# Own tokens in two column parts, the third slab in another buffer, and sums and weight scalings on GpSimd

### Which function is being tuned?

```python
h = rmsnorm(x, g_mix)
p = h @ w_in              # lru_x, lru_gate, sc_b, sc_c, sc_v, gate_lru, gate_sc
xc = causal_dwconv(lru_x, lru_conv_w) + lru_conv_b
y_lru = rg_lru(xc, lru_wa, lru_ba, lru_wx, lru_bx, lru_lambda)
y_lru = (gelu(lru_gate) * y_lru) @ lru_w_out
y_sc = (sc_b * causal_dwconv(sc_c * sc_v, sc_conv_w)) @ sc_w_out
merged = sigmoid(gate_lru) * y_lru + sigmoid(gate_sc) * y_sc
x = x + merged @ w_o
h = rmsnorm(x, g_ffn)
u = causal_dwconv(h @ ffn_w_up, ffn_conv_w)
x = x + (silu(u[..., :D_FF]) * u[..., D_FF:]) @ ffn_w_down
return rmsnorm(x, g_final)
```

### What was edited?

- The own tokens are loaded, squared, summed and scaled in two column parts, the first of 686 columns (A) and the second of 342 (B). Each part has its own row of sums (`rowA`, `rowB`). Most of B's squares are summed by GpSimd (`saccP`).
- The order of the pieces ahead of the first block becomes `HEAD`: 24 pieces, first those of columns A, of which four chase the scaled chunks, then those of B. The 48 others are spread over the units.
- Slab 0 is asked for after the thirteenth A chunk, slab 1 during the sums of B; the third slab lies in the buffer of the second token tile (`slabx`), and tile 9 waits for it.
- The squares of the first block go into two rings, and GpSimd sums the odd chunks (`waccP`); `first_sums` adds both parts on TensorE and stands ahead of chunk 8 of the first block and no longer of chunk 4.
- Six of the eight weight scalings go from VectorE to GpSimd, all ahead of the load of slab 5. The small gate weights are loaded later.

```diff
@@ -49,24 +49,28 @@
-SC = [("sc", c, p, t) for c in range(8) for p in "cvb" for t in range(3)]
-NSTART = 5
+
+
+CA = T3[2]
+ALL_SC = [("sc", c, p, t) for c in range(8) for p in "cvb" for t in range(3)]
+HEAD = [("sc", c, p, t) for c, p in ((0, "c"), (0, "v"), (0, "b"), (1, "c")) for t in range(2)]
+HEAD += [("sc", c, p, 2) for c, p in ((0, "c"), (0, "v"), (0, "b"), (1, "c"))]
+HEAD += ALL_SC[12:24]
+NCHASE = 4
+HEAD_BANK = (0, 1, 2, 3, 4, 5, 6, 0, 1, 2, 3, 7, 1, 2, 4, 5, 3, 6, 0, 7, 1, 2, 6, 7)
 def piece_plan():
-    rest = list(SC[NSTART:])
-    pre = [[rest.pop(0) for _ in range(7)], [rest.pop(0) for _ in range(5)], [rest.pop(0)]]
+    rest = list(ALL_SC[24:])
     plan = [[[], [], []] for _ in range(NU)]
-    for i in range(24):
-        for _ in range(2 if i == 14 else 1):
-            plan[i][0].append(rest.pop(0))
-        if i < 22:
+    plan[0][0].append(rest.pop(0))
+    plan[0][1] += [rest.pop(0), rest.pop(0)]
+    plan[0][2].append(rest.pop(0))
+    for i in range(1, 23):
+        plan[i][0].append(rest.pop(0))
+        for _ in range(3 if i == 5 else 0 if i in (6, 22) else 1):
             plan[i][1].append(rest.pop(0))
-        for _ in range((0, 5, 5, 9, 13, 18).count(i)):
-            plan[i][1].append(rest.pop(0))
-        if i == 0:
-            plan[i][2].append(rest.pop(0))
     assert not rest
     for w in (1, 2):
         plan[8 * w - 2][0] += [("rs", w, 0), ("rs", w, 1)]
...
@@ -74,12 +78,12 @@
         plan[NPRE - 1 + c][2].append(("lg", c, 0))
         plan[NPRE + c][0].append(("lg", c, 1))
         plan[NPRE + c][1].append(("lg", c, 2))
-    return pre, plan
-
-
-PRE, PLAN = piece_plan()
-
-PIECES = PRE[0] + PRE[1] + PRE[2] + [p for u in PLAN for s in u for p in s]
+    return plan
+
+
+PLAN = piece_plan()
+
+PIECES = HEAD + [p for u in PLAN for s in u for p in s]
 PIECE_NO = {p: n for n, p in enumerate(PIECES)}
...
@@ -193,7 +198,8 @@
 RESULT_NO = {key: n + 1 for n, (key, _) in enumerate(RESULTS)}
 SLAB_LAST = {s: n + 1 for n, (_, slabs) in enumerate(RESULTS) for s in slabs}
-SLOT = [j % 2 if j < 12 else (0, 2, 3, 1, 4, 5)[(j - 12) % NSLOT] for j in range(len(SLABS))]
+SLOT = [j if j < 3 else (j + 1) % 2 if j < 12 else (1, 2, 3, 0, 4, 5)[(j - 12) % NSLOT] for j in range(len(SLABS))]
+SLOT[2] = NSLOT
 SLOT_USE = [SLOT[:j + 1].count(SLOT[j]) for j in range(len(SLABS))]
 SLOT_BEFORE = [max([i for i in range(j) if SLOT[i] == SLOT[j]], default=None) for j in range(len(SLABS))]
...
@@ -260,15 +266,19 @@
         sb_cv = at("sb_cv", [128, WM], F32, R_D + O_SC + 4128)
         hs = [at("hs%d" % i, [128, W], F32, R_D + O_SC + 4128 * i) for i in range(2)]
-        xm_off = [R_D + 4128 * k for k in range(8)] + [R_D + O_SC + 4128 * k for k in range(2)]
+        xm_off = [R_D + O_SC + 4128 * k for k in range(2)] + [R_D + 4128 * k for k in range(8)]
         xm_off += [R_Z + 4128 * k for k in range(3)] + [R_E + 3 * SLAB + 8256 + 4128 * k for k in range(3)]
         xm = [at("xm%d" % k, [128, WM], F32, xm_off[k]) for k in range(KC)]
-        sq0 = [at("sqa%d" % i, [128, WM], F32, R_E + 3 * SLAB + 4128 * i) for i in range(2)]
+        sqA = [at("sqa%d" % i, [128, CA], F32, R_E + 3 * SLAB + 2752 * i) for i in range(2)]
+        sqB = [at("sqb%d" % i, [128, WM - CA], F32, R_E + 3 * SLAB + 1376 * i) for i in range(5)]
+        saccP = at("sacc_p", [128, WM - CA], F32, R_E + 3 * SLAB + 1376 * 5)
         sacc0 = at("sacc_m", [128, WM], F32, R_D + O_RS)
         xf = [at("xf%d" % i, [128, 1024], F32, R_D + (4096 * i if i < 8 else O_XT + 4096 * (i - 8))) for i in range(10)]
         wsq = [at("wsq%d" % i, [128, 1024], F32, R_E + 3 * SLAB + 4096 * i) for i in range(2)]
         wacc = at("wacc", [128, 1024], F32, R_D + O_RS)
+        wsqP = [at("wsqp%d" % i, [128, 1024], F32, R_E + 4 * SLAB + 4096 * i) for i in range(2)]
+        waccP = at("waccp", [128, 1024], F32, R_E + 5 * SLAB)
         wst = [at("wst%d" % i, [128, 8, 256], F32, R_Y + 32768 + 8192 * i) for i in range(2)]
         wlx = at("wlx", [128, 4, KC, 256], BF16, R_E + 2 * SLAB)
...
@@ -377,6 +392,12 @@
             if k < 2:
                 return 8 + k, 1
             return (k - 2) % 8, (k - 2) // 8 + 1
+
+        def square_of(k):
+
+            if k < 2:
+                return (wacc, waccP)[k]
+            return (wsq, wsqP)[k % 2][k // 2 % 2]
         def xT_use(m):
...
@@ -425,10 +446,35 @@
                     return 2 + GW * p[3], 2 + GW * (p[3] + 1)
                 return T3[p[3]], T3[p[3] + 1]
+            def head_waits(n):
+
+                if n in (7, 8):
+                    pe.wait_ge(scc_out, n - 6)
+                elif n in (9, 10):
+                    pe.wait_ge(cv_done, n - 8)
+                elif n == 11:
+                    pe.wait_ge(h_done, 2 * KC)
+                elif n == 12:
+                    pe.wait_ge(scc_out, 3)
+                elif n == 13:
+                    pe.wait_ge(cv_done, 3)
+                elif n in (14, 15, 16):
+                    pe.wait_ge(z_done, n - 13)
+                elif n in (17, 18, 19):
+                    pe.wait_ge(scc_out, n - 13)
+                elif n in (20, 21):
+                    pe.wait_ge(cv_done, n - 16)
+                elif n == 22:
+                    pe.wait_ge(z_done, 6)
+                elif n == 23:
+                    pe.wait_ge(scc_out, 8)
+
             def piece(p):
                 n, bk = PIECE_NO[p], piece_bank(p)
-                if n == THREE:
+                if n < len(HEAD):
+                    head_waits(n)
+                elif n == THREE:
                     pe.wait_ge(lx_copied, 8)
                 elif n >= 2:
                     name, cnt = evac_count(PIECES[n - (3 if n > THREE else 2)])
...
@@ -451,16 +497,21 @@
                 wait_slab(key)
                 wv = slab_view(key, 16)
                 for k in range(KC):
+                    if n == 2 * NCHASE:
+                        pe.wait_ge(h_done, KC + k + 1)
                     last = pe.matmul(ps[:, bk, 0:c1 - c0], lhsT=wv[:, k, w0:w0 + 128], rhs=hT[:, k, c0:c1],
                                      start=(k == 0), stop=(k == KC - 1))
                 last.then_inc(result, 1)
             def first_sums():
-                pe.wait_ge(cv_done, 2)
-                pe.wait_ge(wacc_done, KC - 1)
+                pe.wait_ge(cv_done, 6)
+                pe.wait_ge(z_done, 4)
+                pe.wait_ge(wacc_done, KC // 2 - 1)
+                pe.wait_ge(waccp_done, KC // 2 - 1)
                 for b in range(2):
-                    last = pe.matmul(ps[:, 4 + b, :], lhsT=onesf[:, :], rhs=wacc[:, 512 * b:512 * (b + 1)], start=True, stop=True)
+                    pe.matmul(ps[:, 4 + b, :], lhsT=onesf[:, :], rhs=wacc[:, 512 * b:512 * (b + 1)], start=True, stop=False)
+                    last = pe.matmul(ps[:, 4 + b, :], lhsT=onesf[:, :], rhs=waccP[:, 512 * b:512 * (b + 1)], start=False, stop=True)
                 last.then_inc(result, 1)
             def lx_project(i):
...
@@ -468,10 +519,10 @@
                 w, c = i // 8, i % 8
                 b0 = lx_bank(i)
                 if i == 0:
-                    pe.wait_ge(scc_out, 2)
+                    pe.wait_ge(scc_out, 9)
                 elif i == 1:
-                    pe.wait_ge(scc_out, 3)
-                    pe.wait_ge(cv_done, 1)
+                    pe.wait_ge(cv_done, 7)
+                    pe.wait_ge(z_done, 5)
                 elif i < NPRE + 2:
                     pe.wait_ge(lx_scaled, i - 1)
                 else:
...
@@ -484,7 +535,7 @@
                     wait_slab(("in", c))
                 for k in range(KC):
                     if i == 0:
-                        if k == 4:
+                        if k == 8:
                             first_sums()
                         pe.wait_ge((x_cast, x_cast_v)[k % 2], k // 2 + 1)
                     elif 1 <= w < NWIN and c == 0 and k % 4 == 0:
...
@@ -524,33 +575,37 @@
             pe.wait_ge(macc_done, KC - 1)
             pe.wait_ge(const_done, 8)
-            for b, n in enumerate((512, 512, 4)):
-                pe.matmul(ps[:, 5 + b, 0:n], lhsT=onesf[:, :], rhs=sacc0[:, 512 * b:512 * b + n],
-                          start=True, stop=True).then_inc(result, 1)
+            for b in range(2):
+                last = pe.matmul(rowA[:, b, :], lhsT=onesf[:, :], rhs=sacc0[:, CA // 2 * b:CA // 2 * (b + 1)],
+                                 start=True, stop=True)
+            last.then_inc(result, 1)
             wait_slab(("in", 8))
             wv0 = slab_view(("in", 8), 16)
             for k in range(KC):
                 pe.wait_ge(h_done, k + 1)
-                for n in range(NSTART):
-                    c0, c1 = sc_cols(SC[n])
-                    w0 = sc_slab(SC[n])[1]
-                    last = pe.matmul(ps[:, n, 0:c1 - c0], lhsT=wv0[:, k, w0:w0 + 128], rhs=hT[:, k, c0:c1],
+                for n in range(NCHASE):
+                    c0, c1 = sc_cols(HEAD[n])
+                    w0 = sc_slab(HEAD[n])[1]
```

(244 more changed lines are left out.)

1 line of the change is left out of this document (added).

### Where does the old version spend its time?

How to read it: one execution, slowest core, us unless ns; L and a number is a source line. 1 busy time by engine, 2 the same in 40 slices (tenths; PEclk the granted TensorE clock), 3 DMA queues, 4 the chain that set the end, 5 groups by cost and what they waited for, 6 DMA issues and landing times.

```text
span 1934.9 us, 30002 instructions; the slowest of 8 cores (1930.3 to 1934.9 us)
## 1 busy us (share of the span) xinstructions
PE 1859.7 (96%) x11508; PEld 1131.4 (58%) x11582; DVE 1069.0 (55%) x1183; ACT 745.4 (39%) x814; POOL 109.0 (6%) x177
## 2 busy tenths in 40 slices
PE   0899999999999999999999999999999999999997
PEld 0555555555566666666666656656565565656565
DVE  5888898988751211113564364563545546354557
ACT  5568897788861010111223313223131221313244
POOL 0000000000000000000000000000000000000025
PEclk9899999999999999999999999999999999999999
DMA  9986835136363454446274343425344342534304
GB/s 273 267 226 138 177 114 109 23 66 110 70 134 66 74 86 82 78 76 133 76 135 85 69 83 70 82 50 101 68 83 77 66 88 52 102 69 84 68 20 175
DMA packets 40189, 193.63 MB, mean 100 GB/s; under 512 B 3952, under 2 KB 16496, under 8 KB 20848
## 3 DMA queue, kind: packets, MB, share of 16 engines
q0 software_dynamic: 18432, 132.65, 38.7%
q1 hardware_dynamic: 21616, 59.05, 9.4%
HBM read 315.94 MB, written 8.39 MB: 168 GB/s over the span
## 4 chain that ended last, share of the span: by engine, by line
PE 88%; DVE 3%; DMA 3%; issue 3%; ACT 2%; SPq 1%; DVEq 0%; POOL 0%; ACTq 0%; POOLq 0%
PE ps L664 31%; PE ps L419 17%; PE ps L684 13%; PE ps L500 10%; PE ps L454 7%; PE ps L620 6%; PE ps L716 2%; DMA xm<-xmT 1%; PE ps L520 1%; DMA xT<-xpT 1%; PE ps L538 1%; DMA slab<-w_inp 1%; PE ps L634 1%; DVE xc L1116 1%; SPq L1487 1%
## 5 line engine op out<-in xcount | busy, mean ns | idle before, releaser
L664 PE MATMUL ps<-h2T,slab 128*128 128x342 bf16 x4128 | 600.6, 307 | 0.0
L664 PEld LDWEIGHTS ps<-h2T,slab 128*128 128x128 bf16 x4128 | 399.9, 97 | 200.5 <-issue 2.9
L684 PE MATMUL ps<-gated,slab 128*128 128x512 bf16 x1125 | 247.2, 379 | 1.4
L454 PE MATMUL ps<-hT,slab 128*128 128x342 bf16 (+1 forms) x1456 | 226.2, 310 | 6.2 <-DVE zT L1072 2.1
L1385 DVE TENSOR_TENSOR xr<-ps,xr 128x1024 f32<-128x1024 f32 x144 | 172.4, 1223 | 97.5 <-PE ps L684 97.5
L419 PE MATMUL ps<-hT,slab 128*128 128x342 bf16 x1488 | 223.2, 308 | 0.0
L1353 DVE SCALAR_TENSOR_TENSOR acv<-upv,par_s,acv 128x1024 f32<-128x1024 f32 x88 | 112.9, 1283 | 194.7 <-ACT acv L994 194.6
L454 PEld LDWEIGHTS ps<-hT,slab 128*128 128x128 bf16 x1456 | 142.4, 98 | 88.2 <-issue 8.9
L684 PEld LDWEIGHTS ps<-gated,slab 128*128 128x128 bf16 x1152 | 112.7, 98 | 134.6
L419 PEld LDWEIGHTS ps<-hT,slab 128*128 128x128 bf16 x1488 | 144.8, 97 | 73.4
L1353 DVE SCALAR_TENSOR_TENSOR acg<-upg,par_s,acg 128x1024 f32<-128x1024 f32 x88 | 112.8, 1282 | 117.8 <-ACT acg L994 117.7
(11 more groups left out here) (143 smaller groups left out, 1815.7 us busy)
## 6 DMA issues: line engine op xcount, KB each, us to landing
slab<-w_up POOLq DMA_DIRECT2D x44, 1024.0 KB, 8.8
slab<-w_inp POOLq DMA_DIRECT2D x36, 1024.0 KB, 10.6
slab<-w_dn POOLq DMA_DIRECT2D x22, 1024.0 KB, 10.5
xt<-xw SPq DMA_DIRECT2D x16, 1024.0 KB, 10.1
xm<-xmT SPq DMA_DIRECT2D x16, 514.0 KB, 14.8
xs<-xmT SPq DMA_DIRECT2D x48, 171.0 KB, 8.1
xf<-xpT SPq DMA_DIRECT2D x16, 512.0 KB, 18.3
wst<-w_lx SPq DMA_DIRECT2D x8, 1024.0 KB, 13.3
```

Source lines behind the costliest of these rows:

```text
L454: last = pe.matmul(ps[:, bk, 0:c1 - c0], lhsT=wv[:, k, w0:w0 + 128], rhs=hT[:, k, c0:c1], start=(k == 0), stop=(k == KC - 1))
L664: last = pe.matmul(ps[:, 3 * wi + g, 0:GW], lhsT=wv[:, k, wi * 128:wi * 128 + 128], rhs=h2T[:, g, k, :], start=(k == 0), stop=(k == KC - 1))
L684: last = pe.matmul(ps[:, d0 + nb, :], lhsT=wd[cl // 2][:, cl % 2, m * 128:(m + 1) * 128], rhs=gated[H % 2][:, cl, nb * 512:(nb + 1) * 512] ...
```

### How fast was the old version?

| what | value |
|---|---|
| time, median of 3 (lowest, highest) | 1936.74 us (1936.46, 1936.91) |
| profiled execution, its own time | 1936.45 us |
| its span, slowest core (all cores) | 1934.9 us (1930.3 to 1934.9) |
| TensorE matmul busy | 1859.7 us, 96% |
| VectorE, ScalarE, GpSimd busy | 1069.0, 745.4, 109.0 us |
| TensorE's longest wait (row sums for the summed squares, L528) | 37.2 us |
| VectorE's sum of squares, 128x1028 f32 (L1188) | 1230 ns |
| GpSimd's sum of squares in the last stage, 128x384 f32 (L1476) | 1001 ns |
| DMA busy in the first three of 40 slices (48.4 us each), tenths | 9, 9, 8 |

### Did it help?

Run time went up by 1.3%.

The changed kernel takes 1963.03 us, the kernel before 1936.83 us on the same chip (medians of four runs each): 1.0132 times the time, 95% interval 1.0112 to 1.0152. It is 26 us slower, where 11 us faster was forecast and the range ended at 1936 us. The profiled execution took 1961.57 us, and the mean granted clock of its cores is 0.990 to 0.993 (0.995 to 0.999 before).

What follows compares the result with a forecast made beforehand. In the first 100 us the start and density of TensorE's projections set the end; TensorE is then busy throughout. 16 us lead - 4 us stalls - 1 us idle = 11 us faster, 1926 us, range 1918 to 1936.

Steps and rivals of the forecast that it cites:

- 16 us of lead at the first block's projection: Ahead of the first block: twenty-four pieces reach its projection near 97 us, seventeen before at 99 us; seven more, 16 us.
- 4 us of stalls on the way there: Up to the first block: 4 us lost, as DMA engines are saturated to 100 us and a fourth slab must arrive.
- The start in two column parts: At the start: 686 columns first, sums and roots by 30 us, slab 8 near 35 us, sixteen scalings end near 44 us.
- Slab 9 near 47 us, eight pieces done near 56 us: In the chase: slab 9 arrives near 47 us, third columns ready after four pieces behind it, eight pieces done near 56 us.
- GpSimd's arithmetic should hide: On GpSimd: sums of about 2.7 us each and scalings of about 0.7 us should hide.
- the strongest way to be wrong: GpSimd's scalings ahead of slab loads delay slab 13; TensorE waits 15 us in the units, about 1941 us; slower had 0.06.
- The scalings taken from VectorE are a gain: In 140 to 500 us: VectorE, 86% busy, loses the scalings of 350 ns, set against fewer pieces to fill idle time.
- The sums taken from VectorE are a gain: On GpSimd: sums of about 2.7 us each should hide there; no separate size was given for VectorE's gain.
- Fewer pieces in the units cost 1 us: In 140 to 500 us: TensorE idles only 7 us; with fewer pieces to fill it, 1 us more idle was allowed.

### Why was the prediction wrong?

The prediction said 1926 us, 11 us faster, and the kernel takes 1963.03 us, 26 us slower (1.0132 times, 1.0112 to 1.0152). The main cause is that GpSimd issues the weight slabs in the order of its instruction stream, and the change put its own arithmetic in front of two of these loads: slab 9, the second to be loaded, and slab 13, the sixth. With the changed kernel's load of slab 13 moved ahead of the 48 scalings, and nothing else, it took 1951.39 us; with slab 9 moved ahead as well (behind one sum instead of seven) it took 1944.32 us. Those two places are worth 19 of the 26 us (22 by the ratios to the kernel before on each chip, 1.0132 against 1.0018). What is left, and the start's gain that never shows, goes to units with fewer pieces and to a first block that is not ready when TensorE is.

The prediction's sum was 16 us of lead at the first block's projection, less 4 us of stalls on the way there, less 1 us for units with fewer pieces. The 12 us of lead that this leaves at the block were 3.4 us, with a wait of 10.7 us for slab 9 on the way; the 1 us was 7.0 us; and the 15.1 us that TensorE waited for slab 13 stood in no term.

Point by point:

- **The start in two column parts.** Said: slab 8, which the chase needs, near 35 us, and scaling at 0.88 us per chunk. Right but for small sizes: the chase starts at 37.6 us (49.6 before), and a 686-column scaling takes 923 ns. TensorE leads by 11.8 us there (median of the eight cores against before).
- **Slab 9 near 47 us, eight pieces done near 56 us.** This step failed. The slab landed at 61.46 us and TensorE stood for 10.7 us. The load is asked for at 43.36 us, behind seven sums of 0.91 us which wait for chunks of the last third of the tokens (the one that held them landed at 38.8 us); then it takes 18.1 us among the other loads. The diff shows the order; the prediction gives no time for the request. With the request at about 37 us, and slab 13 moved too, the lead at the first block was 13.6 us instead of 3.4 us. With the request at about 23 us, 5.3 us of the gain came back as a wait for the part's sums: the DMA engines were busy 94% of 22 to 48 us, and the last of the own tokens landed at 48.7 us and not at 42.4 us.
- **GpSimd's arithmetic should hide.** This step failed, and it was the dearest. The sums were sized well (2641 ns against 2.7 us), but a scaling of 128x256 took 918 ns at the median and not 0.7 us, and 48 of them 57.27 us, which is 13 us more than 48 times the median: 18 of them took 1428 to 2478 ns, and each of these began while VectorE was at work (more on this below). They were not hidden, because the load of slab 13 stands behind them: asked for at 173.28 us, landed at 183.65 us, 15.1 us of waiting, with a stretch of 17.1 us at half clock (granted 0.50) that begins in it and slows some 5 us of work behind it. The prediction named this as the strongest way to be wrong and priced it at 15 us on top of its forecast of 1926 us (1941 us), and gave slower a chance of 0.06. The wait's size was right, but in part by luck: it gave no working for the 15 us, and with all scalings at their median the request would have come up to 13 us earlier (an estimate, 57.27 - 48 x 0.918 us). What the number lacked was everything else that failed with it.
- **The scalings taken from VectorE are a gain.** Right, and for more than was meant. With them back on VectorE the kernel took 1961.31 us, 10 us more than with them on GpSimd and slab 13 ahead: VectorE then stood idle 9.0 us for weights (one load was under way for 19.69 us), and TensorE waited 8.1 us for a product that VectorE had behind them. What GpSimd takes over is the waiting as well as the 349 ns of each scaling (48 of them, 16.8 us); how much of the 10 us is due to either was not separated.
- **The sums taken from VectorE are a gain.** Wrong. In the changed kernel VectorE's own sums of 128x1024 rose from 1222 to 2075 ns. With the seven sums back on VectorE, in the kernel with both slabs moved, it took 1940.61 us against 1944.32 us (intervals overlap): no gain.
- **Fewer pieces in the units cost 1 us.** Wrong. Between units 4 and 24 the changed kernel loses 7.0 us beside the slab's wait. The kernel before with nothing but six more pieces ahead lost the same 7.0 us between units 2 and 24, in the same waits: for the tanh of a gate (4.7 us in all, 1.9 before), for the next window's tokens, and for `sb_c`. TensorE's 98% busy share there came in part from the pieces, which cover the chain through ScalarE and VectorE; the prediction read the small idle time as room. That kernel took 1958.25 us, 20 us more than before. The other 13 us were lost ahead of unit 2, where TensorE waited for VectorE's products (7.6 us in two waits behind 100 us); whether another order of VectorE's work would have spared these was not tried. So moving pieces ahead gains at most what TensorE would have stood idle there.

TensorE's milestones (the start of a stage, median of the eight cores, against the kernel before at the same amount of work) divide the loss of the changed kernel: -11.8 us at the start, +8.4 us up to the first block, +4.9 us to unit 0, +0.3 us to unit 2, +15.8 us with slab 13, +7.0 us to unit 24, -0.5 us behind it, 24.1 us for the median core. The trace of the slowest core shows where most of the 4.9 us lies: TensorE waited 1.5 us for VectorE's last sum, the row sums are now eight matmul records of 592 ns and no longer four, as both engines' parts are added (3.5 us against 1.7), and with the piece gone that stood between the block and unit 0 it waited 1.3 us for VectorE's cast `xcb`. None of this was in the prediction. With both slabs moved the step was 9.7 us, and 4.2 us when VectorE did the odd sums too, so GpSimd's sums have a part in it on the median core. The loads of the first block's chunks now wait until the own tokens are in: VectorE's last cast of a chunk started at 96.4 us before, 2.6 us ahead of TensorE's first matmul of the block, and at 115.2 us in the changed kernel, 4.8 us behind it. What an earlier load of the chunks would give was not tried.

### What carries over to other kernels?

Before work is given to an idle engine, list what its instruction stream already carries, above all DMA requests, and ask for each request behind the new work when it is needed and when it will now be made; put the requests ahead of the arithmetic wherever their buffers allow. An engine with nothing urgent behind it is the one that may wait for late weights, even if it computes slowly: here the kernel was 10 us faster with the scalings there. And a stage in which TensorE is 98% busy may owe that to filler work (here the pieces): taking filler out of it uncovers the waits of the chain below, so a gain at the start must be checked against what the moved work was hiding.
